# Attention logits as 64-row matmul pairs in the two row halves of TensorE, in a two-layer encoder trunk

**Profile.** How to read it: one execution, slowest core, us unless ns; L and a number is a source line. 1 busy time by engine, 2 the same in 40 slices (tenths; PEclk the granted TensorE clock), 3 DMA queues, 4 the chain that set the end, 5 groups by cost and what they waited for, 6 DMA issues and landing times. The chain is left out here.

```text
span 2791.4 us, 43476 instructions
## 1 busy us (share of the span) xinstructions
PE 2604.9 (93%) x16328; PEld 2250.3 (81%) x16328; DVE 1197.6 (43%) x2561; ACT 868.3 (31%) x1971; POOL 327.1 (12%) x228
## 2 busy tenths in 40 slices
PE   5999999996999888799899999999996999999898
PEld 4788888995887777588688888889996888888787
DVE  6411111105788767555421111111012777777565
ACT  4211111005777766412221111111002555555121
POOL 1121212100000003111111121211100001101000
PEclk9999999998999999799899999999997999999899
DMA  5444523119345508566453433222226768775552
GB/s 175 122 133 129 173 68 96 52 47 208 80 83 117 118 26 218 156 239 219 152 167 113 128 121 113 87 64 79 59 44 135 173 158 182 167 178 116 174 211 76
DMA packets 237856, 359.65 MB, mean 129 GB/s; under 512 B 59524, under 2 KB 136112, under 8 KB 236896
## 3 DMA queue, kind: packets, MB, share of 16 engines
q1 hardware_dynamic: 223808, 311.43, 40.5%
q0 software_dynamic: 11168, 41.95, 5.3%
q10 hardware_dynamic: 2688, 3.67, 0.6%
HBM read 223.75 MB, written 138.70 MB: 130 GB/s over the span
## 5 line engine op out<-in xcount | busy, mean ns | idle before, releaser
L524 PE MATMUL p_acc<-p_h_hi,p_w_hi 128*128 128x512 f32 x1440 | 565.0, 392 | 16.4 <-DVE p_h_lo L468 16.4
L524 PE MATMUL p_acc<-p_h_hi,p_w_lo 128*128 128x512 f32 x1440 | 561.6, 390 | 0.0
L524 PE MATMUL p_acc<-p_h_lo,p_w_hi 128*128 128x512 f32 x1440 | 561.6, 390 | 0.0
L524 PEld LDWEIGHTS p_acc<-p_h_hi,p_w_hi 128*128 128x128 f32 x1440 | 271.5, 189 | 74.8 <-DVE p_h_lo L468 19.7
L524 PEld LDWEIGHTS p_acc<-p_h_hi,p_w_lo 128*128 128x128 f32 x1440 | 271.0, 188 | 56.6
L524 PEld LDWEIGHTS p_acc<-p_h_lo,p_w_hi 128*128 128x128 f32 x1440 | 271.4, 188 | 55.5
L238 DVE SCALAR_TENSOR_TENSOR p_lo_out<-p_acc,p_hi_out 128x512 fp32r<-128x512 f32 x116 | 80.1, 691 | 486.1 <-ACT p_hi_out L222 486.1
L1244 ACT ACTIVATE c_prob<-c_logits,c_neg_max 128x640 f32<-128x640 f32 (+4 forms) x256 | 185.4, 728 | 207.1 <-DVE c_neg_max L1219 207.0
L1219 DVE CUSTOM_DVE_ANT_0 c_logits<-c_logits,c_bias 128x640 f32<-128x640 f32 (+4 forms) x256 | 185.8, 762 | 122.4 <-PE c_logits L1140 122.2
L222 ACT ACTIVATE p_hi_out<-p_acc 128x512 fp32r<-128x512 f32 x116 | 69.5, 599 | 510.3 <-PE p_acc L524 495.1
L521 PE MATMUL p_acc<-p_w_hi,p_h_lo 128*128 128x256 f32 (+1 forms) x768 | 225.4, 293 | 3.1 <-issue 3.1
(11 more groups left out here) (167 smaller groups left out, 4004.6 us busy)
## 6 DMA issues: line engine op xcount, KB each, us to landing
scr_qh<-p_hi_out SPq DMA_DIRECT2D x116, 256.0 KB, 2.5
scr_ql<-p_lo_out SPq DMA_DIRECT2D x116, 256.0 KB, 2.9
scr_gt<-p_f_out SPq DMA_DIRECT2D x128, 128.0 KB, 1.9
ready_w<-in_w_in_odd POOLq DMA_DIRECT2D x16, 1024.0 KB, 6.7
c_k<-scr_qh SPq DMA_DIRECT2D x60, 256.0 KB, 8.3
c_k<-scr_ql SPq DMA_DIRECT2D x60, 256.0 KB, 9.9
p_w_raw<-in_w_in_even POOLq DMA_DIRECT2D x10, 1024.0 KB, 6.8
o_x<-in_x SPq DMA_DIRECT2D x16, 512.0 KB, 4.3
```

The source lines that it names most:

```text
L524: last = nc.tensor.matmul(acc[v % 4][:, :], wt[:, half, c * n + cc * P:c * n + (cc + 1) * P], ht[:, c, b * BLK:(b + 1) * BLK], **flags)
```

**Starting point.**

- median of 3 runs: 2793.43 us (2789.69 to 2796.32)
- the profiled execution: its time, and its span: 2793.07 us, 2791.4 us
- granted clock, mean: 0.974
- TensorE matmul (PE) busy: 2604.9 us, 93% of the span
- VectorE (DVE) busy: 1197.6 us, 43%
- ScalarE (ACT) busy: 868.3 us, 31%
- read from and written to HBM: 223.75 MB, 138.70 MB
- logits matmuls (L668, L1140), first and last start: A 648.8 to 1007.6, B 1033.1 to 1153.2, C 2126.5 to 2572.2 us

**Computes.**

```python
# A, per head: two maps of causal logits, subtracted after the softmax
s = einsum('bhmqd,bhmkd->bhmqk', q, k) * 64 ** -0.5 + bias
p = softmax(where(allowed, s, -inf));  attn = p[:, :, 0] - lam * p[:, :, 1]
o = rms_norm(einsum('bhqk,bhkd->bhqd', attn, v), subln_g) * (1 - lam_init)
# B: keys of this and the previous chunk of 64, softmax over logits and a sink
# C: keys of this and the 8 previous chunks, per-head clipped relative bias
x = x + (o * silu(gate)) @ w_out          # after each layer; then a final rms_norm
```

**Modification.** For A, both maps of a head, and for B and C, two heads, are worked on together. The high parts of the pair stand in one tile of 128 partitions, one head or map in each half, and so do the low parts. The logits take three passes (high by high, high by low, low by high; low by low is dropped), and each pass is two matmuls of 64 rows, one in each row half, into two PSUM tiles. In B and C a step is now one query tile of two heads.

```diff
 # A
+                n, at, tiles = parts[g][which]
+                if n + 1 >= RING:
+                    pe.wait_ge(moved, n + 1 - RING + 1)
                 for first in range(0, tiles, TPB):
                     some = min(TPB, tiles - first)
-                        for s in range(2):
-                            q = q_sb[h % 2][m][s][:, i * P:(i + 1) * P]
-                            last = nc.tensor.matmul(logits[n % RING][:, first * P:(first + some) * P], q,
-                                                    k_sb[h % 2][m][:, (at + first) * P:(at + first + some) * P], start=s == 0, stop=s == 1)
+                    for turn, (x, y) in enumerate(((0, 0), (0, 1), (1, 0))):
+                        for m in range(2):
+                            rows = slice(m * HD, (m + 1) * HD)
+                            last = nc.tensor.matmul(logits[(n + m) % RING][:, first * P:(first + some) * P], q_sb[h % 2][x][rows, i * P:(i + 1) * P],
+                                                    k_sb[h % 2][y][rows, keys], start=turn == 0, stop=turn == 2)
...
-        LOADS = 13
+        LOADS = 5
...
 # B and C
-                if k >= 2:
-                    pe.wait_ge(max_done if sinks else exp_done, k - 1)
+                if s >= 1:
+                    pe.wait_ge(max_done, 2 * s)
...
                 for lo, hi, tile in cuts:
-                    for s in range(2):
-                        last = nc.tensor.matmul(s_ps[:, lo:hi], q_sb[b][:, i * P:(i + 1) * P],
-                                                k_sb[b][s][:, tile * P:tile * P + hi - lo], start=s == 0, stop=s == 1)
+                    for n, (x, y) in enumerate(((0, 0), (0, 1), (1, 0))):
+                        for half in range(2):
+                            rows = slice(half * HD, (half + 1) * HD)
+                            last = nc.tensor.matmul(logits[half][:, lo:hi], q_sb[b][x][rows, i * P:(i + 1) * P],
+                                                    k_sb[kb][y][rows, tile * P:tile * P + hi - lo], start=n == 0, stop=n == 2)
```

```diff
-                s = logits[k % 2][:, END - w * P:END + SPARE]
-                to = s
...
+                nc.vector.tensor_tensor_reduce(out=prob[:, j, 0:n + SPARE], in0=logits[half][:, END - n:END + SPARE], in1=bias[:, b, WIDE - n:WIDE + SPARE],
+                                               scale=1.0, scalar=HIGHEST, op0=ALU.add, op1=ALU.min, accum_out=neg_max[:, j:j + 1]).then_inc(max_done, 1)
```

```diff
-                    for half in range(2):
-                        sp.dma_start(to[half], o_out[half * HD:(half + 1) * HD, n % 2, :].rearrange("d (u c) -> d u c", c=P)).then_inc(stored[n % 2], 16)
+                sp.dma_start(scr["ot"][rows, r * BLK:(r + 1) * BLK], o_out[:, n % 2, :]).then_inc(stored[n % 2], 16)
...
+                    if r == 0 and hp == HP - 1:
+                        sp.wait_ge(stored[0], 16 * (STORES // 2 * hp + 1))
+                        sp.wait_ge(stored[1], 16 * (STORES // 2 * hp))
+                        sp.wait_ge(qk_done, TILES * hp)
+                        post.load(sp)
```

More of the change, by code:

```diff
@@ L544, in diff_attn @@
         st = Stage(nc, ctx, "a", before)
[L546 to L549, removed]
+        own = st.sb("own", [P, 5, SEQ], F32R)
+        q_sb = [[of[:, x, :] for x in range(2)] for of in (share, own)]
+        k_sb = [[of[:, 2 + x, :] for x in range(2)] for of in (share, own)]
+        v_sb = [of[:, 4, :].bitcast(F32).rearrange("p (t c) -> p t c", c=P) for of in (share, own)]
         PART = 2 * BLK
@@ L582, in diff_attn @@
         for g, (h, i) in enumerate(steps):
[L583 to L589, removed]
+            n = i + 1
+            last = min(n, PART // P)
+            parts[g] = []
+            for at, tiles in [(0, n - last)] * (n > last) + [(n - last, last)]:
+                parts[g].append((part, at, tiles))
+                part += 2
         turns, diffs = {}, {}
@@ L602, in diff_attn, with load_part, load_v @@
         block = ctx.enter_context(nc.Block())
-        def load_map(eng, h, m, n):
+        def load_part(eng, h, n, x):
             cols = slice(n * BLK, (n + 1) * BLK)
[L606 to L612, removed]
+            b, loaded, part_ = h % 2, head_loaded[h % 2][n], scr[("qh", "ql")[x]]
+            eng.dma_start(q_sb[b][x][:, cols].bitcast(F32), part_[h * P:(h + 1) * P, cols]).then_inc(loaded, 16)
+            eng.dma_start(k_sb[b][x][:, cols].bitcast(F32), part_[A_W + h * P:A_W + (h + 1) * P, cols]).then_inc(loaded, 16)
+        def load_v(eng, h, n):
+            eng.dma_start(v_sb[h % 2][:, n * TPB:(n + 1) * TPB, :],
+                          scr["v0_a"][n * BLK:(n + 1) * BLK, h * P:(h + 1) * P].rearrange("(t p) c -> p t c", p=P)).then_inc(head_loaded[h % 2][n], 16)
         @block.sync
@@ L655, in _, with qk @@
         def _(pe):
-            def qk(g, m):
+            def qk(g, which):
                 h, i = steps[g]
-                if m == 0 and i % TPB == 0:
+                if which >= len(parts[g]):
+                    return
+                if which == 0 and i % TPB == 0:
                     pe.wait_ge(head_loaded[h % 2][i // TPB], 16 * LOADS * (h // 2 + 1))
[L661 to L665, removed]
-                        for s in range(2):
-                            q = q_sb[h % 2][m][s][:, i * P:(i + 1) * P]
-                            last = nc.tensor.matmul(logits[n % RING][:, first * P:(first + some) * P], q,
-                                                    k_sb[h % 2][m][:, (at + first) * P:(at + first + some) * P], start=s == 0, stop=s == 1)
-                    last.then_inc(qk_done, 1)
+                n, at, tiles = parts[g][which]
+                if n + 1 >= RING:
+                    pe.wait_ge(moved, n + 1 - RING + 1)
+                for first in range(0, tiles, TPB):
+                    some = min(TPB, tiles - first)
+                    keys = slice((at + first) * P, (at + first + some) * P)
+                    for turn, (x, y) in enumerate(((0, 0), (0, 1), (1, 0))):
[3 more added lines that the diff above has]
+                                                    k_sb[h % 2][y][rows, keys], start=turn == 0, stop=turn == 2)
+                last.then_inc(qk_done, 1)
             left = [0, 0]
@@ L736, in link, with maximum @@
                 dve.wait_ge(chain, links[0])
-            def maxima(g, m):
+            def maximum(g, which, m):
                 h, i = steps[g]
                 j = (2 * g + m) % 4
-                if m == 0 and g >= 3:
+                n, at, tiles = parts[g][which]
+                if which == 0 and m == 0 and g >= 3:
                     dve.wait_ge(turned_done, turns[g - 3][-1][0] + 1)
[L743 to L754, removed]
@@ new lines, in maximum @@
+                if which == 0 and m == 1 and g >= 2:
+                    dve.wait_ge(diff_done, diffs[g - 2][-1][0] + 1)
+                dve.wait_ge(qk_done, n // 2 + 1)
+                to = prob[m][g % (3 - m)][:, at * P:(at + tiles) * P]
+                source = logits[(n + m) % RING][:, 0:tiles * P]
+                if which < len(parts[g]) - 1:
+                    nc.vector.tensor_tensor_reduce(out=to, in0=source, in1=zeros[:, 0:tiles * P], scale=1.0, scalar=HIGHEST,
+                                                   op0=ALU.add, op1=ALU.min, accum_out=part_max[:, j:j + 1]).then_inc(moved, 1)
+                    return
@@ L756, in difference @@
+                start = HIGHEST
+                if which == 1:
+                    dve.wait_ge(moved, n - 1 + m)
+                    start = part_max[:, j:j + 1]
+                nc.vector.tensor_tensor_reduce(out=to, in0=source, in1=bias[:, h, PART - tiles * P:PART], scale=1.0, scalar=start,
+                                               op0=ALU.add, op1=ALU.min, accum_out=neg_max[:, j:j + 1]).then_inc(moved, 1)
             def difference(g):
@@ L776, in _ @@
             for g in range(G + 3):
+                if g < G and len(parts[g]) > 1:
+                    maximum(g, 0, 0)
+                    maximum(g, 0, 1)
                 if g < G:
-                    maxima(g, 0)
+                    maximum(g, len(parts[g]) - 1, 0)
                 if 1 <= g <= G:
@@ L839, in __init__ @@
     def __init__(self, nc, ctx, keep, scr, share):
[L840 to L843, removed]
+        self.nc, self.keep, self.scr, self.share = nc, keep, scr, share
+        self.v_sb = ctx.enter_context(nc.sbuf_tensor("ready_v", [P, 2, TILES, HD], F32))
         self.bias = ctx.enter_context(nc.sbuf_tensor("ready_bias", [P, B_HEADS, NEAR + 1], F32))
         self.loaded, self.bias_loaded, self.masked = (ctx.enter_context(nc.semaphore(f"ready_{x}")) for x in ("loaded", "bias_loaded", "masked"))
-        self.LOADED = 16 * 14
+        self.LOADED = 16 * 13
     def load(self, sp):
[L849 to L856, removed]
+        q_row, k_row, scr, share = 2 * A_W, 3 * A_W, self.scr, self.share
+        for b in range(2):
+            for x, part in enumerate((scr["qh"], scr["ql"])):
```

(144 more changed lines are left out.)

195 lines of the change are left out of this document (86 added, 109 removed).

**After the run.** Change in run time: +2.8%.

| | before | after |
|---|---|---|
| median | 2791.62 us (4 runs) | 2870.97 us (2867.39 to 2872.04, 4 runs) |
| ratio, 95% interval | | 1.0279 [1.0262, 1.0297] |
| span of the profiled execution | 2791.4 us | 2869.4 us |
| granted clock, mean | 0.974 | 0.957 |
| first logits of A to first of B | 384.3 us | 520.2 us |

The account below looks back on a forecast made before the run. TensorE was taken to bound all three attentions; cheaper logits less tiling changes left about 25 us, loads 15 us and earlier output-stage loads some 5 us, in all 45 us off: 2750 us, range 2705 to 2825.

Parts of the forecast that it names:

- the term for A: Attention A: 640 logits matmuls come to about 130 us on TensorE, of which a quarter, 32 us, is saved.
- has room except in A's longest tiles: All three attentions: VectorE, at 43% of the span, does not bound them, apart from A's longest tiles.
- If the two 64-row matmuls of a pair run at the same time, three passes replace four: Logits on TensorE: a quarter less time, about 35 us in C, 32 us in A, perhaps 7 us in B.
- the 0.1 us estimated: TensorE's extra tiling changes: estimated 0.1 us each, at most 0.23 us; some 450 changes take back 40 us.
- 35 less 13 for the hand-overs of 128 steps: Attention C: 0.32 us a step saved, about 35 us over 128 steps, before the cost of changing the tiling.
- The strongest way to the other side: Weight loads of the halves do not overlap: C and B lose about 50 us, 2820 us; slower in all 0.29.
- The loads: TensorE's waits for first tiles, 19.2 us in A and 19.4 us in C: 15 us of it comes back.
- the earlier loads of the output stages: Output stages: loads issued earlier save some 5 us.
- the sign: Whole kernel: faster 0.66, within 0.2% 0.05, slower 0.29.

**Why the prediction was wrong.**

2750 us was forecast, with a range of 2705 to 2825; 2870.97 us was measured, 2.8% slower than before.

- **The main cause of the slowdown is the order of work in A.** A took 135.9 us more, all else 57.9 us less. The change takes both maps of a head together, and for query tiles with two parts of logits TensorE makes the last part of both maps late in its step. All that hung on map 0's complete logits then came late: its minimum, the difference of the step before behind it on VectorE, and its exponential with two copies behind it on ScalarE; TensorE's next transposes wait for these. Three changes of order on the changed kernel, with matmuls, tiles and ring as they were, gave it all back: the difference ahead of the last parts 54.9 us, the copies ahead of the exponential 26.7 us, the last parts one place earlier on TensorE 54.3 us, together 135.9 us (2735.7 us); A itself came back from 520.2 to 382.2 us. Put into the kernel before, a late difference alone cost 57.1 us. And with A taken one map at a time again, but in passes of 64 rows, the kernel took 2802.9 us, 68 us less than the changed one, though A's logits then cost TensorE about 200 us where they had cost 142; the 64-row passes and the new loads are thus not the cause. Only the late difference was tried in the kernel before as well: the early copies and the earlier last parts are not a return to its order, and it might gain by them too.
- **The step that failed** is the term for A: "In A twelve matmuls take 2.52 us; 640 logits matmuls come to about 130 us, a quarter is 32 us", with the sentence on VectorE that "has room except in A's longest tiles". The sum treated A like C, as TensorE's work, and looked at the cost of matmuls and not at which of them VectorE waits for. The diff showed the reordering and it got no term; it cost 135.9 us. And even with the order mended A took 382 us against 384 before. TensorE's logits had become cheaper as forecast: from the starts of their series to the next rows' starts, without waits for loads, they took about 118 us, and 142 before. But in most long steps, 6.1 to 8.9 us each, VectorE was busy 5.1 to 7.6 us and TensorE 5.3 to 8.0; before the change VectorE was busy as long, 7.6 of 8.1 us in the longest step but one. So little room was left for a cheaper TensorE; which of the two holds these steps was not tried.
- **"If the two 64-row matmuls of a pair run at the same time, three passes replace four": right.** In C a full step's logits went from 1.30 us to 1.07 us. A quarter less would have been 0.98 us; most of the other 0.09 us is the change of tiling before the transposes, 0.08 us, near the 0.1 us estimated. From the first to the last logits matmul C took 27.6 us less, of which 11.1 us are waits for loads (below); the other 16.5 us stand against 22 forecast, 35 less 13 for the hand-overs of 128 steps, and 5.8 us are new waits of TensorE for VectorE's minima.
- **The strongest way to the other side, that weight loads of the two halves do not overlap and C and B lose about 50 us: did not happen.** C gained, and B's logits took 37.3 us where they had taken 40.3. The 50 us were built on the price of short matmuls one behind another, 0.11 us each, which does not tell whether two loads in different row halves run beside each other. They do: twelve matmuls with weights of their own take 1.07 us, 0.09 us each. The rest of the 15.3 us by which B's stretch is shorter is not the matmuls': 7.3 us of waits for ScalarE's copies of the output, which themselves waited for the stores, are gone, and one ahead of the output stage is shorter (next point).
- **The loads: right in size, partly in another place.** TensorE's wait at A's start fell from 19.2 to 13.9 us, and another of 1.8 us went. In C all waits for loads went from 25.2 to 13.7 us, but the one at the start only from 11.8 to 11.4; the rest, 13.4 us that became 2.3, came at later heads. Together 18.6 us, where 15 were forecast. For the earlier loads of the output stages 5 us were forecast; TensorE's wait ahead of their first matmuls fell from 12.7 to 5.6 us and from 7.9 to 4.1 us, together 10.9. In the kernel before, the loads of the first blocks stood ahead of the last head's store in the queue: that store was issued at 1166.56 us, and the first matmul came at 1169.7; after the change they were all issued before B's last logits (1275.7 us). This fits the shorter wait; no run separates it. What made the 7.1 us between the start of the first output stage and C is open.
- **The range failed with the sign:** the way in which the time could end slower was sought in TensorE's array only, and a stage in which TensorE, VectorE and ScalarE wait for one another was given no rival of its own.
- **Not separated:** the granted clock in A fell from 0.98 to 0.85 while TensorE waited. With 512 matmuls added in A that nobody reads it rose to 0.92, and the kernel got slower by 51.5 us, nearly all that was added; but they stood in the chain. How much of the 135.9 us is the clock's is open; it came back to 0.96 with the order.

**What to carry to other kernels.**

Before counting what a cheaper matmul saves, list for each engine what it does in which order, and ask for every wait how early in its step the producer now makes the thing: work that is joined in pairs is ready when the later half is ready, and all that stood behind the first half moves with it. Price such a stage by the longest closed chain over engines, and look which engine's own work fills the step. When a change loses where it should gain, tabulate the step time by the size of the step; a jump at one size points to the branch of the code that does it, and here three changes of order gave back everything.

**What the runs showed of the hardware.**

- Two 64-row matmuls in different row halves run side by side: twelve with 3840 columns in all (384 or 256 each) take 1.07 us. Six of 512 columns in one and the same half take 1.56 us, 0.23 us from start to start, as 128-row ones do, and twelve, six in each half, 1.59 us. The Trainium skill, "TensorEngine Tiling (Array Packing)", Key Properties, says that different tiles can load weights and multiply in parallel; the traces agree.
- The side-by-side running doesn't need alternation in the program: with three matmuls of one half, then three of the other, C's step took 1.09 us and they still started in pairs. With a strict order at most two of the six could overlap, five slots and not three. The Trainium skill, "TensorE: Matmul & The Clock Gate", The mechanism, says that matmuls start and end in program order; here the time and the starts speak against it across row halves. The trace doesn't name the half of a matmul, so which two ran together is inferred.
- A change to and from 64-row tiling costs little: the last 256-column pair of C's logits is followed by the transposes after 0.21 us, against 0.12 us before. From the values to the logits it is 1.24 us in both kernels; the values, with 64 weight columns, stood between the two already. The Trainium skill, "TensorEngine Tiling (Array Packing)", Key Properties, says that a change of mode drains the engine; some 0.08 us a step is what the trace shows of it.
